# Column tiles of 363, 363 and 362 in place of 512, 512 and 64, and eight conditioning rounds woven into the first normalisation

## The chip, the cores and the metric

The kernel runs on all 8 cores of one Trainium2 chip (two dies, cores 0 to 3 and 4 to 7). Every core runs the same program on its own share of the tokens, and no core talks to another. The metric is the device time of the slowest core, in microseconds (us). On a core five engines work side by side, each with its own queue in strict order: PE (TensorE, the matmuls), ACT (ScalarE), DVE (VectorE), POOL (GpSimd) and SP (SyncE); the last two only issue transfers here, apart from some setup. 16 DMA engines carry all transfers of a core.

## The reference, cut to what matters

One decoder layer over 8,192 prompt tokens and 512 sample tokens, width 2048:

```
mod  = silu(c) @ w_ada + b_ada                     # 6 vectors of 2048 per conditioning row
h    = rms(x, g_mix) * (1 + sc_m) + sh_m
b_gate, c_gate, hc, u, v, ga, gb = split(h @ w_in)
z    = c_gate * hc;  conv = sum(w_conv[k] * zfull[:, k:k+s]);  ya = b_gate * conv
u = gelu(u);  v = rms(gelu(v), g_v);  yb = u * (tril(w_sg) @ v + b_sg)
x    = x + gt_m * ((sigmoid(ga) * (ya @ w_pa) + sigmoid(gb) * (yb @ w_pb)) @ w_out)
h2   = rms(x, g_ffn) * (1 + sc_f) + sh_f
x    = x + gt_f * ((silu(h2 @ w_gate) * (h2 @ w_up)) @ w_ffn_out)
y    = rms(x, g_final)
```

The weights arrive in fp32 and are cast to bf16 by the transfer that loads them.

## The kernel before, in words

**Tokens.** A core holds 1024 prompt tokens and 64 sample tokens, together T = 1088 columns, and for the convolution 2 more columns from the half before. Activations lie with the channel on the partition and the token along the row (xnT, hT, ya, yb, merged, x1, h2T, actb), so a matmul streams tokens.

**Matmul groups.** `mm_group` (L490) computes 128 output channels for all tokens: for each of `nk` blocks of 128 input channels (a k-step) it issues three matmuls with the same weight block, over the column tiles of `TT` (L27): 512, 512 and 64 columns, each into a PSUM bank of its own. The third has 66 columns in the convolution's first two groups (the 2 extra tokens). Two sets of three banks alternate (`next_set`). A group counts as one operation: those that read its result wait for its last matmul. ACT or DVE then evict the three banks, one instruction each.

**Weights.** `PanelStream` (L250 on) keeps a ring of four panels of 1 MB (16 x 128 rows by 256 columns, in bf16). POOL issues the load of the next panel when the group that used its slot has ended (`release`). Four loads go out at the start; the order of the panels is the order of their use.

**The conditioning.** `ada_round` (L406) uses two panels of w_ada: 16 matmuls of 256 columns for each, an ACT copy of the result (modtok), four small transposes, and a DVE add into modT. After round 7 DVE forms a1, the scale of the first normalisation. There are 24 rounds; 8 run before anything else, one more behind every third panel later on (`ada_tick`).

**The first stretch.** SP issues, in this order: the small inputs; three element-wise loads of w_conv, each of which waits for the one before; the mask, w_sg, the convolution's state; 64 tiny loads of w_sg into the block matrix (L396), each of which waits for the one before, since their destinations overlap as the scheduler sees them; and then the nine chunks of x, two of them in flight. Each chunk of 128 tokens is normalised (L445 to L457): ACT squares and sums, DVE takes the reciprocal and scales, PE transposes 16 blocks in four lots, ACT and DVE copy two lots each into xnT. When all nine are through and a1 is there, ACT and DVE form hT (L459 to L465), 16 rows of channels, and the first matmul group needs all of them.

**Then** come the groups of the convolution branch, v, u, the gates with w_pa and w_pb, w_out, a second normalisation, the FFN in three blocks, and the last normalisation.

**The scheduler** (`Sched`) keeps the program's order on every engine and adds waits from the overlap of address ranges. So an engine that waits holds back all that stands behind it in its queue.

Of the kernel before, what the change touches and what calls it, by code (L numbers as in the profile page):

```python
# [10 lines left out]
ALU = mybir.AluOpType  # L11
# [3 lines left out]
KC = 16  # L15
TP = 1024
TS = 64
T = TP + TS
# [5 lines left out]
NFF = DFF // 128  # L24
EPS = 1e-6
IN_COLS = 9216
TT = [(0, 512), (512, 512), (1024, 64)]  # L27
ENGS = ["pe", "act", "dve", "pool", "sp"]
STAGE = int(os.environ.get("KSTAGE", "9"))
DEBUG = int(os.environ.get("KDEBUG", "0"))  # L30
# [268 lines left out]
def build_nc():  # L299
# [25 lines left out]
    with contextlib.ExitStack() as st:  # L325
# [21 lines left out]
        def construct(S, PSt):  # L347
# [81 lines left out]
                while ada_state[0] < 24:  # L429
                    ada_round()  # L430

            for _ in range(8):
                ada_round()

            xnT = V(R2, 0, F32, [KC, TH])
            hT = V(R1, 0, BF16, [KC, TH])
            xt = [V(R1, 34880 + i * 8192, F32, [D]) for i in range(2)]
# [2 lines left out]
            for c in range(9):  # L440
                rows = 128 if c < 8 else TS + 2
                src = I["xp"][c * 128:(c + 1) * 128, :] if c < 8 else I["xsh"][:, :]
                xt_c = xt[c % 2][0:rows]
                xn_c = xn[c % 2][0:rows]
                S.dma("sp", xt_c, src, "xt%d" % (c % 2))  # L445
                S.act(xn_c, xt_c, AF.Square, accum_out=ss[0:rows, c:c + 1])
                S.act(sd[0:rows, c:c + 1], ss[0:rows, c:c + 1], AF.Sqrt, bias=EPS, scale=1.0 / D)
                S.recip(rstd[0:rows, c:c + 1], sd[0:rows, c:c + 1])
                S.ts(xn_c, xt_c, rstd[0:rows, c:c + 1], None, ALU.mult)
                for q in range(4):  # L450
                    b = bank_ctr[0] % 6
                    bank_ctr[0] += 1
                    S.transposes([(PS[:, b, kk * 128:kk * 128 + rows], xn_c[:, (4 * q + kk) * 128:(4 * q + kk + 1) * 128])
                                  for kk in range(4)], ident)
                    src_ps = PS[:, b, :].rearrange("p (k t) -> p k t", t=128)[:, :, 0:rows]
                    dst = xnT[:, 4 * q:4 * q + 4, c * 128:c * 128 + rows]
                    S.copy("act" if q % 2 == 0 else "dve", dst, src_ps)  # L457
            a1 = C["a1"]
            for k in range(KC):  # L459
                S.act(hT[:, k, 0:TP], xnT[:, k, 0:TP], AF.Identity, bias=modT[:, k, 0:1], scale=a1[:, k, 0:1])  # L460
# [26 lines left out]
                    S.dma("sp", O["dbg"][:, 4096:4096 + 1090], dbgt[:, 0:1090], "o_dbg3")  # L487
                return

            def mm_group(bset, pan, i, rhs_fn, nk, ncols=(512, 512, 64), tag=""):  # L490
                lst = []
                for k in range(nk):
                    for t in range(3):
                        lst.append((PS[:, bset[t], 0:ncols[t]], pan[:, k, i * 128:(i + 1) * 128], rhs_fn(k, t, ncols[t]),
                                    k == 0, k == nk - 1))
                S.mms(lst, tag=tag)

            def rhs_h(buf):
                return lambda k, t, n: buf[:, k, TT[t][0]:TT[t][0] + n]

# [18 lines left out]
            for hf in range(2):  # L519
                S.copy("act", zbuf[:, :, 1026:1122].rearrange("p j (b s) -> p j b s", s=6)[:, :, :, 0:2],  # L520
                       C["scT"][:, 4 * hf:4 * hf + 4, :].rearrange("p j (b k) -> p j b k", k=2))
                for which in range(3):
                    colbase = [1024, 2048, 0][which] + hf * 512
                    for pi in range(2):
                        pan = PSt.acquire(I["w_in"], 0, KC, colbase + pi * 256, 256)
                        for i in range(2):
                            jj = 2 * pi + i
                            j = 4 * hf + jj
                            bset = next_set()
                            n2 = 66 if which < 2 else 64  # L530
                            mm_group(bset, pan, i, rhs_h(hT), KC, (512, 512, n2), tag="A%d_%d" % (which, j))
                            p0, p1, p2 = (PS[:, bset[0], :], PS[:, bset[1], :], PS[:, bset[2], :])
                            if which == 0:
                                S.copy("act", zbuf[:, jj, 2:514], p0)
                                S.copy("act", zbuf[:, jj, 514:1026], p1)
                                S.copy("act", zs_view(jj)[:, :, 2:6], p2[:, 0:64].rearrange("p (b s) -> p b s", s=4))
                                S.copy("act", zbuf[:, jj, 0:2], p2[:, 64:66])
                            elif which == 1:
                                S.tt(zbuf[:, jj, 2:514], p0, zbuf[:, jj, 2:514], ALU.mult)
                                S.tt(zbuf[:, jj, 514:1026], p1, zbuf[:, jj, 514:1026], ALU.mult)  # L540
                                S.tt(zs_view(jj)[:, :, 2:6], p2[:, 0:64].rearrange("p (b s) -> p b s", s=4),
                                     zs_view(jj)[:, :, 2:6], ALU.mult)
                                S.stt(zbuf[:, jj, 0:2], p2[:, 64:66], C["hmaskB"][:, 0:1], zbuf[:, jj, 0:2], ALU.mult, ALU.mult)
# [12 lines left out]
                                S.copy("act", cso[:, j * 128:(j + 1) * 128], PS[0:34, 7, 0:128])  # L556
                            else:
                                S.tt(ya[:, j, 0:512], p0, convb[:, jj, 0:512], ALU.mult)
                                S.tt(ya[:, j, 512:1024], p1, convb[:, jj, 512:1024], ALU.mult)
                                S.tt(ya[:, j, 1024:T], p2[:, 0:64], convb[:, jj, 1024:T], ALU.mult)  # L560
# [33 lines left out]
            for pu in range(4):  # L594
                pan = PSt.acquire(I["w_in"], 0, KC, 3072 + pu * 256, 256)
                for i in range(2):
# [14 lines left out]
                    lst.append((o, ones1[0:1, :], bsg_s[0:1, g, :, :], False, True))  # L611
                    S.mms(lst, tag="sp%d" % g)
                    for t in range(3):
                        o0, n = TT[t]
# [60 lines left out]
            for m in range(KC):  # L675
                if m % 2 == 0:
# [7 lines left out]
                lst.append((PS[:, bset[2], 256:256 + TS], xs[0:TS, 8, :]))  # L684
# [5 lines left out]
                S.stt(x1[:, m, 0:512], PS[:, bset[0], :], gt1[:, m, 0:1], xT[:, 0:512], ALU.mult, ALU.add)  # L690
                S.stt(x1[:, m, 512:1024], PS[:, bset[1], :], gt1[:, m, 0:1], xT[:, 512:1024], ALU.mult, ALU.add)
                S.tt(tmp64[:].rearrange("p (b s) -> p b s", s=4), PS[:, bset[2], 0:TS].rearrange("p (b s) -> p b s", s=4),
                     gt1[:, m, 1:17].unsqueeze(2).broadcast_to([128, NB, 4]), ALU.mult)
                S.tt(x1[:, m, TP:T], tmp64[:], PS[:, bset[2], 256:256 + TS], ALU.add)
                if m == 0:
                    S.act(acc, x1[:, m, :], AF.Square)
                else:
# [39 lines left out]
            for (j0, j1) in [(0, 16), (16, 32), (32, 44)]:  # L737
# [17 lines left out]
                for mp in range(8):  # L755
                    pan = PSt.acquire(I["w_ffn_out"], j0 * 128, nk, mp * 256, 256)
                    for i in range(2):
                        m = 2 * mp + i
                        bset = next_set()
                        mm_group(bset, pan, i, rhs_y(actb), nk, tag="fo%d_%d" % (j0, m))  # L760
                        S.stt(x1[:, m, 0:512], PS[:, bset[0], :], gt2[:, m, 0:1], x1[:, m, 0:512], ALU.mult, ALU.add)
                        S.stt(x1[:, m, 512:1024], PS[:, bset[1], :], gt2[:, m, 0:1], x1[:, m, 512:1024], ALU.mult, ALU.add)
                        t64 = tmp64[:].rearrange("p (b s) -> p b s", s=4)
                        S.tt(t64, PS[:, bset[2], 0:TS].rearrange("p (b s) -> p b s", s=4),
                             gt2[:, m, 1:17].unsqueeze(2).broadcast_to([128, NB, 4]), ALU.mult)
                        S.tt(x1[:, m, TP:T], x1[:, m, TP:T], tmp64[:], ALU.add)
                    PSt.release()
# [98 lines left out]
```

How the kernel before makes its waits and increments, by code:

```python
                def _f(eng):  # L139
                    waited = {}
                    for op in sched.ops[ename]:
                        for d in op.deps:
                            if d.is_dma:
                                key, val, sem = ("d", d.dsem), 16 * d.dcount, dsem[d.dsem]
                            else:
                                key, val, sem = ("e", d.eng), d.event, esem[d.eng]
                            if waited.get(key, 0) >= val:
                                continue
                            waited[key] = val
                            eng.wait_ge(sem, val)
                        ins = op.fn(eng)
                        if op.is_dma:
                            ins.then_inc(dsem[op.dsem], 16)
                        elif op.needs_inc:
                            ins.then_inc(esem[ename], 1)
                    if ename == "sp":
                        for n, c in sched.dma_counts.items():
                            eng.wait_ge(dsem[n], 16 * c)
```

## Time and profile before

| | us |
|---|---|
| median of 2 runs | 2654.84 (2644.24 to 2665.45) |
| profiled execution | 2433.39 |
| its span on the slowest core (core 0) | 2431.9 |
| spans of the eight cores | 2407.4 to 2431.9 |

PE is busy for 84% of the span, DVE for 18%, ACT for 12%, POOL for 8%. The span begins with about 358 us before the first large matmul group, and what follows is nearly all matmuls. The profiled execution is one execution; it is shorter than the two runs of the table, and all rows below are from it.

### The profile page before, as it was taken

The numbers are of one execution on the slowest core, as the hardware profiler recorded it, in microseconds if no ns is written. First come the engines' busy times: TensorE is split into PE (matmuls) and PEld (weight loads), VectorE is DVE, ScalarE is ACT, GpSimd is POOL, SyncE is SP. The second block draws the span as 40 slices with busy tenths as digits, with TensorE's granted clock in tenths as the row PEclk, the third lists the DMA queues.
The fourth block names the chain that finished last, engine by engine and source line by source line (L and its number), as shares of the span: only waits on it lengthen the run. The fifth ranks groups of instructions, "written<-read, shape, count | busy, mean of one in ns | idle before, by whom it ended". The sixth has DMA issues, their size and how long they took to land.

```text
span 2431.9 us, 31891 instructions; the slowest of 8 cores (2407.4 to 2431.9 us)
## 1 busy us (share of the span) xinstructions
PE 2034.9 (84%) x13076; PEld 1073.3 (44%) x13076; DVE 442.1 (18%) x899; ACT 299.0 (12%) x635; POOL 199.7 (8%) x190
## 2 busy tenths in 40 slices
PE   2330239989899999999999399999999999999995
PEld 1220224446755444454455144444444444444444
DVE  0000232221110111111233500002200112100134
ACT  0000351011310111001122410000000000000004
POOL 2110000001000111111100000000000000000000
PEclk8665559999978999999999699999999999999996
DMA  9990315687824797999976245555555555555533
GB/s 115 128 117 0 121 35 65 88 109 92 103 47 60 93 115 90 126 114 116 126 130 118 35 56 75 76 72 69 70 70 70 70 70 70 69 70 70 83 40 147
DMA packets 374905, 206.24 MB, mean 85 GB/s; under 512 B 13559, under 2 KB 372055, under 8 KB 372442
## 3 DMA queue, kind: packets, MB, share of 16 engines
q0 software_dynamic: 342784, 174.07, 57.6%
q1 hardware_dynamic: 31981, 30.15, 4.4%
q8 instruction: 106, 1.74, 0.3%
q14 instruction: 34, 0.28, 0.0%
HBM read 368.43 MB, written 9.84 MB: 156 GB/s over the span
## 4 chain that ended last, share of the span: by engine, by line
PE 79%; DMA 11%; ACT 4%; DVE 3%; issue 2%; SPq 1%; POOL 0%; DVEq 0%; ACTq 0%; POOLq 0%
PE PS L215 76%; DMA R<-w_sg 7%; ACT R L182 3%; PE PS L229 3%; DMA wconvT<-w_conv 2%; DVE R L185 2%; DMA ring<-w_in 2%; SPq L237 1%; DVE R L195 1%; SPq L235 1%; DVE R L189 0%; ACT modtok L200 0%; DMA R<-xp 0%; POOL ring L237 0%; ACT L182 0%
## 5 line engine op out<-in xcount | busy, mean ns | idle before, releaser
L215 PE MATMUL PS<-R,ring 128*128 128x512 bf16 (+2 forms) x10944 | 1725.1, 321 | 56.7 <-ACT R L182 36.0
L215 PEld LDWEIGHTS PS<-R,ring 128*128 128x128 bf16 x10944 | 828.3, 99 | 943.9 <-issue 98.2
L229 PE MATMUL PS<-ident,R 128*128 128x128 f32 (+5 forms) x456 | 80.7, 343 | 198.0 <-DVE R L195 135.5
L185 DVE TENSOR_TENSOR R<-PS,R 128x512 f32<-128x512 f32 (+3 forms) x216 | 102.2, 529 | 512.6 <-PE PS L215 508.3
L215 PE MATMUL PS<-ring,csilT 128*18 128x256 bf16 x768 | 112.5, 315 | 71.7 <-DMA ring<-w_ada 71.2
L185 DVE TENSOR_TENSOR R<-PS,MISC 128x512 bf16<-128x512 f32 x132 | 62.5, 529 | 590.2 <-PE PS L215 590.2
L229 PEld LDWEIGHTS PS<-ident,R 128*128 128x128 f32 (+5 forms) x456 | 69.3, 183 | 210.0 <-issue 207.6
L182 ACT ACTIVATE MISC<-PS 128x512 f32<-128x512 f32 x132 | 52.9, 474 | 821.6 <-PE PS L215 821.6
L182 ACT ACTIVATE R<-PS 128x512 f32<-128x512 f32 (+5 forms) x192 | 82.8, 479 | 560.1 <-PE PS L215 445.6
L189 DVE SCALAR_TENSOR_TENSOR R<-PS,modT,R 128x512 f32<-128x512 f32 x128 | 90.2, 746 | 314.2 <-PE PS L215 314.2
L215 PEld LDWEIGHTS PS<-ring,csilT 128*18 128x18 bf16 x768 | 77.4, 104 | 103.3 <-issue 78.1
L237 POOL DMA_DIRECT2D ring<-w_ffn_in x44 | 50.2, 1142 | 652.3 <-PE PS L215 652.3
L237 POOL DMA_DIRECT2D ring<-w_ada x48 | 55.0, 1147 | 553.0 <-PE PS L215 540.0
L237 POOL DMA_DIRECT2D ring<-w_in x36 | 41.1, 1141 | 411.9 <-PE PS L215 411.9
L182 ACT ACTIVATE R<-R 128x1088 f32<-128x1088 f32 (+5 forms) x35 | 46.2, 1321 | 207.2 <-DVE R L185 108.2
L215 PE MATMUL PS<-ring,R 128*128 128x256 bf16 (+1 forms) x576 | 63.9, 273 | 0.0
L185 DVE TENSOR_TENSOR modT<-PS,bT 128x72 f32<-128x72 f32 x24 | 5.6, 233 | 301.9 <-PE PS L229 301.9
L215 PEld LDWEIGHTS PS<-ring,R 128*128 128x128 bf16 (+1 forms) x576 | 56.4, 99 | 7.0 <-issue 1.2
L237 POOL DMA_DIRECT2D ring<-w_ffn_out x24 | 26.3, 1097 | 319.5 <-PE PS L215 319.5
L200 ACT COPY R<-PS 128x512 f32<-128x512 f32 (+3 forms) x90 | 39.1, 484 | 103.2 <-PE PS L215 54.5
L200 ACT COPY modtok<-PS 18x512 f32<-18x512 f32 x24 | 13.8, 574 | 281.2 <-PE PS L215 281.2
L185 DVE TENSOR_TENSOR R<-R 128x1088 bf16<-128x1088 f32 (+1 forms) x31 | 40.1, 1293 | 22.0 <-ACT R L182 20.4
(65 smaller groups left out, 366.4 us busy)
## 6 DMA issues: line engine op xcount, KB each, us to landing
ring<-w_ada POOLq DMA_DIRECT2D x48, 1024.0 KB, 18.4
ring<-w_ffn_in POOLq DMA_DIRECT2D x44, 1024.0 KB, 9.0
ring<-w_in POOLq DMA_DIRECT2D x36, 1024.0 KB, 11.9
ring<-w_ffn_out POOLq DMA_DIRECT2D x16, 1024.0 KB, 9.2
R<-xp SPq DMA_DIRECT2D x8, 1024.0 KB, 5.1
R<-xp SPq DMA_DIRECT2D x16, 512.0 KB, 5.2
ring<-w_out POOLq DMA_DIRECT2D x8, 1024.0 KB, 11.5
yp<-R SPq DMA_DIRECT2D x8, 1024.0 KB, 3.9
```

The costliest lines, as they stand in the source:

```text
L182: return self.add("act", lambda e: e.activation(out=out, in_=in_, func=func, **kw), rd, wr, tag=tag)
L185: return self.add("dve", lambda e: e.tensor_tensor(out=out, in0=in0, in1=in1, op=op), [in0, in1], [out], tag=tag)
L189: return self.add("dve", lambda e: e.scalar_tensor_tensor(out=out, in0=in0, scalar=scalar, in1=in1, op0=op0, op1=op1), rd, [out], tag=tag)
L195: return self.add("dve", lambda e: e.tensor_scalar(out=out, in0=in0, scalar1=s1, scalar2=None, op0=op0), rd, [out], tag=tag)
L200: return self.add("act", lambda e: e.copy(out=out, in_=in_), [in_], [out], tag=tag)
L215: ins = e.matmul(o, lhsT=l, rhs=r, start=s0, stop=s1)
L229: ins = e.transpose(out=o, in_=i, identity=ident[0:k, 0:k])
L235: f = lambda e: e.dma_start(out=out, in_=in_, allow_slow_non_contiguous=True)
L237: f = lambda e: e.dma_start(out=out, in_=in_)
```

## The change

Two things are edited.

**Column tiles.** `TT` becomes 363, 363 and 362 columns (364 in the convolution's first two groups). The evictions follow. Where prompt and sample columns are evicted in one form, there are still three instructions. Where they differ, the third bank now holds 298 prompt columns and 64 sample columns, and one instruction more evicts it: an ACT copy or a DVE multiply in the convolution branch, a DVE multiply-add in w_out and in the FFN's last product. The spatial product of the u branch keeps 512, 512 and 64 (`TTSP`).

**Rounds.** The eight rounds before the first normalisation are taken away from there. One of them now stands behind each of the first eight chunks.

```diff
-TT = [(0, 512), (512, 512), (1024, 64)]
+TT = [(0, 363), (363, 363), (726, 362)]
+TTSP = [(0, 512), (512, 512), (1024, 64)]
...
-            for _ in range(8):
-                ada_round()
-
...
                     S.copy("act" if q % 2 == 0 else "dve", dst, src_ps)
+                if c < 8:
+                    ada_round()
...
-            def mm_group(bset, pan, i, rhs_fn, nk, ncols=(512, 512, 64), tag=""):
+            def mm_group(bset, pan, i, rhs_fn, nk, ncols=(363, 363, 362), tag=""):
...
-                            n2 = 66 if which < 2 else 64
-                            mm_group(bset, pan, i, rhs_h(hT), KC, (512, 512, n2), tag="A%d_%d" % (which, j))
+                            n2 = 364 if which < 2 else 362
+                            mm_group(bset, pan, i, rhs_h(hT), KC, (363, 363, n2), tag="A%d_%d" % (which, j))
...
-                                S.tt(zbuf[:, jj, 2:514], p0, zbuf[:, jj, 2:514], ALU.mult)
-                                S.tt(zbuf[:, jj, 514:1026], p1, zbuf[:, jj, 514:1026], ALU.mult)
-                                S.tt(zs_view(jj)[:, :, 2:6], p2[:, 0:64].rearrange("p (b s) -> p b s", s=4),
+                                S.tt(zbuf[:, jj, 2:365], p0[:, 0:363], zbuf[:, jj, 2:365], ALU.mult)
+                                S.tt(zbuf[:, jj, 365:728], p1[:, 0:363], zbuf[:, jj, 365:728], ALU.mult)
+                                S.tt(zbuf[:, jj, 728:1026], p2[:, 0:298], zbuf[:, jj, 728:1026], ALU.mult)
+                                S.tt(zs_view(jj)[:, :, 2:6], p2[:, 298:362].rearrange("p (b s) -> p b s", s=4),
...
-                        S.stt(x1[:, m, 0:512], PS[:, bset[0], :], gt2[:, m, 0:1], x1[:, m, 0:512], ALU.mult, ALU.add)
-                        S.stt(x1[:, m, 512:1024], PS[:, bset[1], :], gt2[:, m, 0:1], x1[:, m, 512:1024], ALU.mult, ALU.add)
+                        S.stt(x1[:, m, 0:363], PS[:, bset[0], 0:363], gt2[:, m, 0:1], x1[:, m, 0:363], ALU.mult, ALU.add)
+                        S.stt(x1[:, m, 363:726], PS[:, bset[1], 0:363], gt2[:, m, 0:1], x1[:, m, 363:726], ALU.mult, ALU.add)
+                        S.stt(x1[:, m, 726:TP], PS[:, bset[2], 0:298], gt2[:, m, 0:1], x1[:, m, 726:TP], ALU.mult, ALU.add)
```

The order on PE in the first stretch, before, from the last of the eight rounds on (PS<-ring,csilT are the matmuls of a round, PS<-ident,modtok its transposes, PS<-ident,R the transposes of x, 16 for each chunk, PS<-ident,MISC those of w_sg and of the convolution's state):

```order
L215 MATMUL PS<-ring,csilT 18x256 x32
L229 MATMUL PS<-ident,modtok 128x18 x4
L229 MATMUL PS<-ident,R 128x128 x128
L229 MATMUL PS<-ident,R 128x66 x16
L229 MATMUL PS<-ident,MISC 128x128 x8
L229 MATMUL PS<-ident,MISC 128x32 x8
```

and now, from the start (the first row is a setup transpose):

```order
L230 MATMUL PS<-ident,bnat 128x96
L230 MATMUL PS<-ident,R 128x128 x16
L216 MATMUL PS<-ring,csilT 18x256 x32
L230 MATMUL PS<-ident,modtok 128x18 x4
L230 MATMUL PS<-ident,R 128x128 x16
L216 MATMUL PS<-ring,csilT 18x256 x32
```

A round's matmuls stood at the head of PE's queue; now the first round stands behind the transposes of the first chunk of x, and the transposes of each later chunk stand behind a round.

The order on ACT in the same stretch, before, with what each instruction waits for (d_xt0 and d_xt1 are the loads of x):

```order
L182 ACTIVATE R<-R 18x2048 [waits d_p_c]
L200 COPY modtok<-PS 18x512 [waits e_pe]
L200 COPY modtok<-PS 18x512 [waits e_pe,e_act] x7
L182 ACTIVATE R,ss<-R 128x2048 [waits d_xt0]
L182 ACTIVATE sd<-ss 128x1 [waits e_act]
L200 COPY R<-PS 128x4x128 [waits e_pe] x2
L182 ACTIVATE R,ss<-R 128x2048 [waits d_xt1]
```

and now:

```order
L183 ACTIVATE R<-R 18x2048 [waits d_p_c]
L183 ACTIVATE R,ss<-R 128x2048 [waits d_xt0]
L183 ACTIVATE sd<-ss 128x1 [waits e_act]
L201 COPY R<-PS 128x4x128 [waits e_pe] x2
L201 COPY modtok<-PS 18x512 [waits e_pe]
L183 ACTIVATE R,ss<-R 128x2048 [waits d_xt1]
```

The copy of a round's result now stands between the chunks, so ACT can't square the next chunk before that round's matmuls have ended. The orders of SP and POOL are the same in both kernels.

## Rows read from the trace of the kernel before

**Rows 1.** Spans and mean granted TensorE clock of the cores.

```profile
core 0: 2431.9 us, clock 0.912
core 6: 2407.4 us, clock 0.912
```

**Rows 2.** The page's 40 slices (60.8 us each): PE, granted clock, DMA.

```profile
PE   2330239989899999999999399999999999999995
PEclk8665559999978999999999699999999999999996
DMA  9990315687824797999976245555555555555533
```

**Rows 3.** Stretches: us, busy time of each engine, granted clock, DMA share, GB/s.

```profile
3.00:170.00 167.00, 58.41 (x305) 36.43 (x305) 3.25 (x12) 7.78 (x10) 25.34 (x29) 0.72 1.18 127
170.00:256.00 86.00, 0.00 (x0) 0.00 (x0) 0.00 (x0) 0.00 (x0) 0.00 (x0) 0.50 0.08 9
256.00:332.00 76.00, 32.52 (x152) 29.42 (x152) 25.13 (x37) 32.12 (x49) 0.00 (x0) 0.59 0.35 118
1404.00:1630.00 226.00, 226.00 (x1472) 109.94 (x1471) 21.32 (x45) 20.13 (x49) 17.11 (x15) 1.00 0.52 68
```

**Rows 4.** PE in order of time, the rounds: start us, us, what, idle before.

```profile
40.05 3.35 PE L215 MATMUL PS<-ring,csilT 128*18 128x256 bf16 x16 [4.31 <-DMA ring<-w_ada]
52.76 3.57 PE L215 MATMUL PS<-ring,csilT 128*18 128x256 bf16 x16 [9.36 <-DMA ring<-w_ada]
...
159.11 3.55 PE L215 MATMUL PS<-ring,csilT 128*18 128x256 bf16 x16 [4.92 <-DMA ring<-w_ada]
163.64 0.39 PE L229 MATMUL PS<-ident,modtok 18*128 18x18 f32 x4 [0.98 <-ACT modtok L200]
```

**Rows 5.** The chain that ended last, in order of time: start us, us, what.

```profile
23.71 28.96 DMA wconvT<-w_conv
52.75 17.59 DMA wconvT<-w_conv
...
75.58 9.62 SPq L237
85.23 10.97 DMA R<-w_sg
...
180.45 1.30 DMA R<-w_sg
...
253.33 2.69 DMA R<-w_sg
256.38 5.88 DMA R<-xp
```

**Rows 6.** In order of time, the chunks of x and the way into the groups.

```profile
262.34 1.91 ACT L182 ACTIVATE R<-R 128x2048 f32<-128x2048 f32 x1 [98.96 <-DMA R<-xp]
267.72 3.65 PE L229 MATMUL PS<-ident,R 128*128 128x128 f32 x16 [103.69 <-DVE R L195]
271.09 1.91 ACT L182 ACTIVATE R<-R 128x2048 f32<-128x2048 f32 x1
...
324.11 1.91 ACT L182 ACTIVATE R<-R 66x2048 f32<-66x2048 f32 x1
330.23 22.67 ACT L182 ACTIVATE R<-R,modT,a 128x1024 bf16<-128x1024 f32 x32
```

**Rows 7.** DMA queue of SP over 256 to 360 us: packets, MB, share.

```profile
q1 hardware_dynamic: 1547, 9.46, 26.4%
```

**Rows 8.** Pieces of the chain that hold matmul groups: start us, us, what.

```profile
357.98 40.43 PE PS L215 x240
1393.86 238.21 PE PS L215 x1536
```

**Rows 9.** Forms of instructions: count, busy us, mean ns, idle before.

```profile
L215 PE MATMUL PS<-R,ring 128*128 128x64 bf16 x3392 | 656.7, 194 | 0.0
L215 PE MATMUL PS<-R,ring 128*128 128x66 bf16 x256 | 50.6, 198 | 0.0
L215 PEld LDWEIGHTS PS<-R,ring 128*128 128x128 bf16 x10944 | 828.3, 99 | 943.9 <-issue 98.2
L185 DVE TENSOR_TENSOR tmp<-PS,modT 128x64 f32<-128x64 f32 x64 | 13.7, 215 | 0.0
```

**Rows 10.** PE's waits for the convolution's small transposes: us in total, times, longest.

```profile
PE PS L229 <- ACT R L200: 17.2, 8, 2.4
```

More of the change, by code:

```diff
@@ L529, in construct @@
                             bset = next_set()
-                            n2 = 66 if which < 2 else 64
-                            mm_group(bset, pan, i, rhs_h(hT), KC, (512, 512, n2), tag="A%d_%d" % (which, j))
+                            n2 = 364 if which < 2 else 362
+                            mm_group(bset, pan, i, rhs_h(hT), KC, (363, 363, n2), tag="A%d_%d" % (which, j))
                             p0, p1, p2 = (PS[:, bset[0], :], PS[:, bset[1], :], PS[:, bset[2], :])
                             if which == 0:
[L534 to L537, printed above, removed]
+                                S.copy("act", zbuf[:, jj, 2:365], p0[:, 0:363])
+                                S.copy("act", zbuf[:, jj, 365:728], p1[:, 0:363])
+                                S.copy("act", zbuf[:, jj, 728:1026], p2[:, 0:298])
+                                S.copy("act", zs_view(jj)[:, :, 2:6], p2[:, 298:362].rearrange("p (b s) -> p b s", s=4))
+                                S.copy("act", zbuf[:, jj, 0:2], p2[:, 362:364])
@@ L542, in construct @@
+                                S.tt(zbuf[:, jj, 728:1026], p2[:, 0:298], zbuf[:, jj, 728:1026], ALU.mult)
+                                S.tt(zs_view(jj)[:, :, 2:6], p2[:, 298:362].rearrange("p (b s) -> p b s", s=4),
                                      zs_view(jj)[:, :, 2:6], ALU.mult)
-                                S.stt(zbuf[:, jj, 0:2], p2[:, 64:66], C["hmaskB"][:, 0:1], zbuf[:, jj, 0:2], ALU.mult, ALU.mult)
+                                S.stt(zbuf[:, jj, 0:2], p2[:, 362:364], C["hmaskB"][:, 0:1], zbuf[:, jj, 0:2], ALU.mult, ALU.mult)
@@ L557, in construct @@
                             else:
-                                S.tt(ya[:, j, 0:512], p0, convb[:, jj, 0:512], ALU.mult)
-                                S.tt(ya[:, j, 512:1024], p1, convb[:, jj, 512:1024], ALU.mult)
-                                S.tt(ya[:, j, 1024:T], p2[:, 0:64], convb[:, jj, 1024:T], ALU.mult)
+                                for t in range(3):
+                                    o0, n = TT[t]
+                                    S.tt(ya[:, j, o0:o0 + n], PS[:, bset[t], 0:n], convb[:, jj, o0:o0 + n], ALU.mult)
                         PSt.release()
@@ L613, in construct @@
                     for t in range(3):
-                        o0, n = TT[t]
+                        o0, n = TTSP[t]
                         S.tt(yb[:, g, o0:o0 + n], PS[:, sset[t], 0:n], gu[:, g % 2, o0:o0 + n], ALU.mult)
@@ L683, in construct @@
                 lst = [(PS[:, 6 + c // 4, (c % 4) * 128:(c % 4 + 1) * 128], xs[:, c, :]) for c in range(8)]
-                lst.append((PS[:, bset[2], 256:256 + TS], xs[0:TS, 8, :]))
+                lst.append((PS[:, bset[2], 384:384 + TS], xs[0:TS, 8, :]))
                 S.transposes(lst, ident, tag="xT%d" % m)
@@ L689, in construct @@
                 mm_group(bset, pan, i, rhs_y(merged), KC, tag="out%d" % m)
-                S.stt(x1[:, m, 0:512], PS[:, bset[0], :], gt1[:, m, 0:1], xT[:, 0:512], ALU.mult, ALU.add)
-                S.stt(x1[:, m, 512:1024], PS[:, bset[1], :], gt1[:, m, 0:1], xT[:, 512:1024], ALU.mult, ALU.add)
-                S.tt(tmp64[:].rearrange("p (b s) -> p b s", s=4), PS[:, bset[2], 0:TS].rearrange("p (b s) -> p b s", s=4),
+                S.stt(x1[:, m, 0:363], PS[:, bset[0], 0:363], gt1[:, m, 0:1], xT[:, 0:363], ALU.mult, ALU.add)
+                S.stt(x1[:, m, 363:726], PS[:, bset[1], 0:363], gt1[:, m, 0:1], xT[:, 363:726], ALU.mult, ALU.add)
+                S.stt(x1[:, m, 726:TP], PS[:, bset[2], 0:298], gt1[:, m, 0:1], xT[:, 726:TP], ALU.mult, ALU.add)
+                S.tt(tmp64[:].rearrange("p (b s) -> p b s", s=4), PS[:, bset[2], 298:362].rearrange("p (b s) -> p b s", s=4),
                      gt1[:, m, 1:17].unsqueeze(2).broadcast_to([128, NB, 4]), ALU.mult)
-                S.tt(x1[:, m, TP:T], tmp64[:], PS[:, bset[2], 256:256 + TS], ALU.add)
+                S.tt(x1[:, m, TP:T], tmp64[:], PS[:, bset[2], 384:384 + TS], ALU.add)
                 if m == 0:
@@ L760, in construct @@
                         mm_group(bset, pan, i, rhs_y(actb), nk, tag="fo%d_%d" % (j0, m))
-                        S.stt(x1[:, m, 0:512], PS[:, bset[0], :], gt2[:, m, 0:1], x1[:, m, 0:512], ALU.mult, ALU.add)
-                        S.stt(x1[:, m, 512:1024], PS[:, bset[1], :], gt2[:, m, 0:1], x1[:, m, 512:1024], ALU.mult, ALU.add)
+                        S.stt(x1[:, m, 0:363], PS[:, bset[0], 0:363], gt2[:, m, 0:1], x1[:, m, 0:363], ALU.mult, ALU.add)
+                        S.stt(x1[:, m, 363:726], PS[:, bset[1], 0:363], gt2[:, m, 0:1], x1[:, m, 363:726], ALU.mult, ALU.add)
+                        S.stt(x1[:, m, 726:TP], PS[:, bset[2], 0:298], gt2[:, m, 0:1], x1[:, m, 726:TP], ALU.mult, ALU.add)
                         t64 = tmp64[:].rearrange("p (b s) -> p b s", s=4)
-                        S.tt(t64, PS[:, bset[2], 0:TS].rearrange("p (b s) -> p b s", s=4),
+                        S.tt(t64, PS[:, bset[2], 298:362].rearrange("p (b s) -> p b s", s=4),
                              gt2[:, m, 1:17].unsqueeze(2).broadcast_to([128, NB, 4]), ALU.mult)
```

## The prediction

> **What bounds the kernel now.** First the spans by core: core 0 is the slowest, 24.5 us behind core 6, at the same granted clock [rows 1]. So the time is that of core 0, and all sums are made there. Then the slices: PE is at nine tenths or more from the seventh slice on, but for one dip in the middle and the last slices; before that it is nearly empty [rows 2]. The kernel has a first stretch of some 358 us that is no matmul work, and a long one that is.
>
> The first stretch, by windows [rows 3]: to 170 us the DMA engines are full (share 1.18), since POOL feeds panels of w_ada as fast as slots come free. From 170 to 256 us no engine works at all and the DMA share is 0.08. Then x is normalised. The chain of waits tells what the kernel waits for in the hole [rows 5]: SP's tiny loads of w_sg, each behind the one before. 13 of the 64 are issued from 85.23 to 180.45 us, 7.3 us each, under the panels' traffic; the other 51 take the 75.9 us from there to 256.38, 1.49 us each, on idle DMA engines. Only then is x asked for.
>
> The long stretch: a window in the FFN holds 1472 matmuls in 226.00 us at full clock, PE busy all the time [rows 3]. That is 1472 / 3 = 490.7 k-steps of 460.6 ns. A k-step streams 1088 columns, 453.3 ns at 2.4 GHz. **So only 7.3 ns of a k-step are anything but streaming.**
>
> **The tiles.** There are 3392 + 256 = 3648 k-steps [rows 9]. Their three matmuls become equal; the columns and the count stay. If the 7.3 ns are a fixed price per matmul (2.4 ns each), nothing is gained. If they all come from the short tile, at most 3648 x 7.3 = 26.6 us are. I take 0: a weight load lasts 99 ns [rows 9], far longer than the short tile's 26.7 ns of streaming, and yet does not show behind it; three of them (297 ns) fit below the 460.6. The Trainium skill, "TensorE: Matmul & The Clock Gate", section "LDWEIGHTS (loading the stationary operand)", puts a load of 128 columns at 107 ns, which by itself would leave about 80 ns open behind a 64-column tile, and 292 us over all k-steps would be there to gain. The trace does not agree: 453.3 + 80 is 533 ns, and the step takes 460.6. By that page the sum would be 2352 us.
>
> Below zero: the middle tile now starts at element 363 of a bf16 row, an odd one, and no matmul of this trace streams from an odd start. The bounds are no cost and, should it be read at half rate, 151 ns per k-step, 552 us. I take no cost, as for all starts seen (0, 512, 1024); the rest is a rival.
>
> The extra evictions: 64 on DVE in w_out and the FFN, 8 more there and 8 on ACT in the convolution. The price of a small one is 215 ns [rows 9]. Beside a group of 16 k-steps (7.4 us) with DVE busy 21.32 of 226 us [rows 3] they cost nothing; were DVE full, 64 x 0.215 = 14 us. On the path they lie where PE waits for the eviction: the eight small transposes of the convolution, behind which PE stands idle for 17.2 us in all [rows 10]. 8 x 0.1 to 0.215 us, with a few stage ends: **1 us** (0 to 2).
>
> **The rounds.** Eight rounds move behind SP's list, since a round now stands behind a chunk of x on PE and ACT. Two things follow, and they pull against each other.
>
> *x comes earlier.* Four panels still load at once; the fourth is there by 52.76 us [rows 4]. The other twelve are asked for only when rounds run, after x. So from about 53 us SP has the DMA engines to itself. The first w_conv load lands at 23.71 + 28.96 = 52.7 us [rows 5], as before. Two more took 17.59 us each under load; idle, the nearest row is a tiny w_sg load, 1.30 us, and with 32 times the elements I take 3 us each (1.3 to 17.6). From there to the first tiny load it was 14.9 us (70.34 to 85.23), 9.62 of it an issue that was held; I take 4 (1 to 14.9). Then 64 loads of 1.49 us: 95.4. x is issued at 52.7 + 6 + 4 + 95.4 = **158 us, not 256.38**. The Trainium skill, "DMA: Bandwidth & Descriptors", section "Queues, rings and completion order", says that a DMA engine serves its queues by turns, a packet each; by that the tiny loads would wait for a turn behind panel packets and not when these are gone. The trace agrees: 7.3 us against 1.49.
>
> *The rounds come later.* x lands 5.96 us after its issue (256.38 to 262.34), and the transposes of chunk 0 end 9.03 us later (267.72 + 3.65) [rows 6]: round 0 starts at 173 us. Its first half takes 3.57 us at the slow clock [rows 4], and POOL issues the fifth panel at about 178. Twelve panels remain. Between the third panel's use (40.05) and the sixteenth's (159.11) 13 panels came, 9.16 us each, with the DMA engines full [rows 4]: 12 x 9.16 = 110 us. The chunks 2 to 8 share the engines: SP's queue took 26.4% of 104 us for about 9 chunks [rows 7], 3.05 us each, 6.5 x 3.05 = 20 us. The last panel is there at 178 + 130 = 308 us. By PE and ACT alone a round would take 7.57 us for the chunk (271.09 to 324.11, seven of them), 7.1 for 32 matmuls and 0.8 for the copy, 15.5 us, against 20 and more by the DMA engines. So the **transfers set the pace**, and the serial order of PE and ACT hides behind them.
>
> From the last panel: 4.5 us to the end of the round (159.11 to its transposes at 163.64) [rows 4]; then chunk 8, from its square to the first row of hT 6.1 us (324.11 to 330.23); from there to the first group 27.75 us (330.23 to 357.98) [rows 6, 8]. 308 + 4.5 + 6.1 + 27.75 = **346 us, against 357.98: 12 us earlier**. The four panels behind the rounds are issued with the last two rounds and land before that.
>
> The bounds of this term: by PE and ACT alone the eight rounds end sooner, 173 + 7 x 15.5 + 7.9 + 6.1 + 27.75 = 323, 35 us earlier. If x came no earlier than 256.38, the start would be 98 us later than in my sum, 444: 86 us later than before.
>
> **Sum:** -12 + 1 + 0 = -11 us: 2433.4 to 2422 on the profiled execution. That one lies 8.3% below the median of the two runs, and no view shows why. The terms are transfers in the first stretch, and I carry them over in us: 2654.84 - 11 = **2644 us**.
>
> **The rivals.** Two per cent (53 us) is about what a measurement of this kernel can tell from no change.
>
> 1. *x stays late.* The tiny loads might be slow for another reason than the panels, or the first four panels and w_conv might drag on. It decides when x is issued after 158 + 11 = 169 us for no gain, and after 222 us for over 2%. At the old 256 us: 2644 + 98 = 2742, slower. Against it speak the 51 loads at 1.49 us; for it, that the stretch from 23.71 to 85.23 us is priced by far rows. 0.10.
> 2. *The odd start is slow.* 53 us are 14.6 ns for each of the 3648 middle tiles, a tenth of their 151 ns. At half rate 3196. Nothing in the trace speaks for or against. 0.05.
> 3. *Both gains are whole.* Panels keep up with PE (-35) and the 7.3 ns go away (-26.6): 2654.84 - 61.6 + 1 = 2594, faster by 2.3%. The panels' 9.16 us speak against the one, the hidden weight loads against the other. 0.12.
> 4. *The short tile hides no weight load in the timed runs.* Something makes those 9% longer than the profiled one. If there the 99 ns load stands open behind the short tile's 26.7, 72 ns x 3648 = 264 us come back: 2380. In the profile such a step would last 525 ns, not 460.6. 0.05.
>
> **Forecast** 0.68: within 2%, some us to either side of 2644; it holds the case that nothing but noise is seen. So faster 0.17 (rivals 3 and 4), same 0.68, slower 0.15 (1 and 2). The range goes down to rival 3, 2594, and up to 2690, where x is late by nearly half of rival 1; rivals 2, 4 and the rest of 1 lie outside.
>
> **What would show it.** The profile of the changed kernel should show x issued near 158 us, tiny w_sg loads of 1.5 us from about 63 us on, rounds 18 to 21 us apart that wait for ring<-w_ada, full DMA engines from 178 to past 300 us, and the first group near 346. In the FFN, three matmuls in 460 ns and no idle PE. It is wrong if x comes after 200 us, if the rounds wait for ACT and not for panels, or if a k-step moves by more than 8 ns.

## The result and the profile after

The changed kernel takes 2443.05 us (median of 11 runs, 2440.2 at the lowest); the kernel before, timed beside it, 2432.13 us (median of 10). The ratio is 1.0054, with a 95% interval of 1.0039 to 1.0069: some 13 us slower. The two runs shown ahead of the prediction lay in a disturbed state that lengthens some executions of any kernel, so the level to compare with is 2432 us, which the profiled execution of before (2433.4 us) already had. The profiled execution after took 2445.31 us.

Spans and clocks of the cores, to set beside [rows 1], then three lines of the page's 40 slices (now 61.1 us each), to set beside [rows 2]:

```profile
core 0: 2443.9 us, clock 0.938
...
core 4: 2416.8 us, clock 0.945
```

```profile
PE   0025458989899999999997299999999999999995
PEclk9996679999888999999999599999999999999996
DMA  8049926867653997999766055555555555455533
```

Core 0 is again the slowest, and its span is 12.0 us longer. On PE the rounds no longer fill the first slices, the matmul groups begin earlier, and the dip in the middle is deeper. The mean granted clock rose from 0.912 to 0.938, and yet the time grew: the clock rose in a stretch where PE has little to do (next fence, 3 to 170 us: 1.00 where [rows 3] have 0.72, with PE busy for 10.87 us).

The same stretches as in [rows 3], in the same columns:

```profile
3.00:170.00 167.00, 10.87 (x69) 8.83 (x69) 3.81 (x8) 10.54 (x12) 9.38 (x15) 1.00 0.37 50
170.00:256.00 86.00, 42.18 (x240) 32.82 (x240) 14.99 (x24) 16.61 (x26) 10.29 (x9) 0.69 1.17 176
256.00:332.00 76.00, 27.74 (x156) 20.66 (x156) 17.90 (x51) 33.73 (x50) 5.72 (x5) 0.59 0.80 104
...
1404.00:1630.00 226.00, 226.00 (x1455) 141.34 (x1454) 21.29 (x45) 18.76 (x48) 17.14 (x15) 1.00 0.52 67
```

The hole of 170 to 256 us is filled (DMA share 1.17 for 0.08). The last line is the surprise: PE is as busy as before, but does 1455 matmuls in the 226 us that held 1472.

The chain that ended last, to set beside [rows 5, 8] (start us, us, what):

```profile
22.61 23.07 DMA wconvT<-w_conv
45.76 2.92 DMA wconvT<-w_conv
50.91 4.81 DMA R<-w_sg
...
144.37 2.70 DMA R<-w_sg
147.42 5.76 DMA R<-xp
...
179.32 39.64 DMA ring<-w_ada
...
223.34 34.50 DMA ring<-w_ada
...
262.64 32.20 DMA ring<-w_ada
...
1190.85 9.29 PE PS L216 x48
...
1335.67 1.28 ACT L183
...
1392.53 241.05 PE PS L216 x1536
...
2389.49 1.95 PE PS L230 x16
```

and the same places of the chain before, as far as [rows 8] do not have them:

```profile
1215.81 7.53 PE PS L215 x48
...
1357.98 1.28 ACT L182
...
2377.18 1.95 PE PS L229 x16
```

PE in order of time, the woven rounds, to set beside [rows 4]; the last row is the first group:

```profile
162.22 4.69 PE L216 MATMUL PS<-ring,csilT 128*18 128x256 bf16 x32
...
199.70 3.57 PE L216 MATMUL PS<-ring,csilT 128*18 128x256 bf16 x16 [10.06 <-DMA ring<-w_ada]
...
294.98 3.57 PE L216 MATMUL PS<-ring,csilT 128*18 128x256 bf16 x16 [1.68 <-DMA ring<-w_ada]
...
333.26 1.98 PE L216 MATMUL PS<-R,ring 128*128 128x363 bf16 x6 [2.60 <-issue]
```

x is asked for at 147.42 us instead of 256.38, the rounds wait for panels, and the first group starts at 333.26 instead of 357.98. **So the first stretch gains 24.7 us.** On core 0 the account then runs: 24.7 us ahead at the first group; 25.0 ahead at the first w_out group (1190.85 against 1215.81); 22.3 ahead at the start of the second normalisation's ACT work (1335.67 against 1357.98); **1.3 ahead at the FFN** (1392.53 against 1393.86); **12.3 behind at the final transposes** (2389.49 against 2377.18). Two places gave the gain back: the second normalisation, 21.0 us, and the FFN, 13.6. The w_out groups add 2.7.

### The second normalisation

The timeline of the first rows of its apply loop, before and then after (start us, us, engine, what, idle before):

```profile
1363.12 1.41 DVE L185 TENSOR_TENSOR R<-PS,R 128x512 f32<-128x512 f32 x3
1364.50 1.24 ACT L182 ACTIVATE R<-R,modT,a 128x1024 bf16<-128x1024 f32 x1 [0.75 <-DVE R L185]
1364.64 0.23 DVE L185 TENSOR_TENSOR R<-R,a 128x64 f32<-128x64 f32 x1
...
1365.11 1.41 DVE L185 TENSOR_TENSOR R<-PS,R 128x512 f32<-128x512 f32 x3
```

```profile
1342.02 1.41 DVE L186 TENSOR_TENSOR R<-PS,R 128x363 f32<-128x363 f32 x3
1343.82 1.24 ACT L183 ACTIVATE R<-R,modT,a 128x1024 bf16<-128x1024 f32 x1 [2.38 <-DVE R L186]
1345.16 0.23 DVE L186 TENSOR_TENSOR R<-R,a 128x64 f32<-128x64 f32 x1 [1.73 <-ACT R L183]
...
1345.64 1.41 DVE L186 TENSOR_TENSOR R<-PS,R 128x363 f32<-128x363 f32 x3
```

Per row, three DVE multiplies write a row of 1088 columns, ACT reads its columns 0 to 1023 and DVE its 64 sample columns. Durations are the same. Before, DVE's sample multiply starts 0.14 us after ACT's and runs beside it; after, it stands idle for 1.73 us until ACT has ended. Rows follow each other every 1.99 us before, and every 3.62 here (3.3 in the middle of the loop); 16 rows of some 1.3 us more make the 21 us.

The cause lies in the third tile. It was the 64 sample columns alone; now one multiply writes 726 to 1087, on both sides of column 1024. The scheduler keeps its dependences by written ranges: ACT's read of 0 to 1023 counts as a reader of that whole range, so DVE's next write in it (the sample multiply, columns 1024 to 1087) waits for ACT. No byte is shared. The wait stands in the instruction order and could have been read there ahead of the run: the 128x64 multiply waits for DVE before, for DVE and ACT after.

### The k-step

The forms of the matmuls, to set beside [rows 9] (count, busy us, mean ns, idle before):

```profile
L216 PE MATMUL PS<-R,ring 128*128 128x363 bf16 x7296 | 1729.4, 321 | 74.6 <-DVE R L186 65.3 <-DMA ring<-w_in 3.7 <-issue 3.2
L216 PE MATMUL PS<-R,ring 128*128 128x362 bf16 x3392 | 1085.7, 320 | 0.0
```

Matmuls overlap in the records, so these means tell no pace, and one goes by starts. From the start of a matmul to the start of the next, in the mean over the FFN at full clock: before 216.7, 215.8 and 28.3 ns (460.8 a k-step); after 153.3, 157.4 and 156.0 (466.7). 363 columns at 2.4 GHz are 151.25 ns. The first tile takes 2.1 more than its columns. The two whose moving operand (the streamed tokens) starts at byte 726 and 1452 of its row take 6.2 and 5.2 more.

### The profile page after: what moved, and what is told of

Read it like the earlier page. It is cut to its first block, busy times and chain, and to the rows that moved or that the text cites. A ratio compares the mean times of both kernels' runs of the same rounds, so it can differ in the third digit from the quotient of the medians.

```text
span 2443.9 us, 32061 instructions; the slowest of 8 cores (2416.8 to 2443.9 us)
## 1 busy us (share of the span) xinstructions
PE 2042.1 (84%) x13076; PEld 1314.8 (54%) x13076; DVE 450.0 (18%) x971; ACT 299.6 (12%) x643; POOL 200.0 (8%) x190
## 4 chain that ended last, share of the span: by engine, by line
PE 80%; DMA 10%; ACT 4%; DVE 2%; issue 2%; SPq 1%; POOL 0%; DVEq 0%; ACTq 0%; POOLq 0%
PE PS L216 78%; DMA ring<-w_ada 4%; DMA R<-w_sg 4%; ACT R L183 3%; PE PS L230 2%; DVE R L186 2%; DMA wconvT<-w_conv 1%; DMA ring<-w_in 1%; SPq L236 0%; DVE R L190 0%; ACT modtok L201 0%; DMA R<-xp 0%; DVE R L196 0%; POOL ring L238 0%; ACT L183 0%
## 5 line engine op out<-in xcount | busy, mean ns | idle before, releaser
L216 PE MATMUL PS<-R,ring 128*128 128x363 bf16 (+2 forms) x10944 | 1743.6, 321 | 74.6 <-DVE R L186 65.3
L216 PEld LDWEIGHTS PS<-R,ring 128*128 128x128 bf16 x10944 | 1073.1, 98 | 732.5 <-issue 100.1
L186 DVE TENSOR_TENSOR R<-PS,R 128x363 f32<-128x363 f32 (+5 forms) x224 | 102.7, 515 | 508.7 <-PE PS L216 504.6
L186 DVE TENSOR_TENSOR R<-PS,MISC 128x363 bf16<-128x363 f32 x132 | 62.5, 530 | 597.4 <-PE PS L216 597.4
L190 DVE SCALAR_TENSOR_TENSOR R<-PS,modT,R 128x363 f32<-128x363 f32 (+1 forms) x192 | 98.2, 567 | 314.7 <-PE PS L216 314.7
L183 ACT ACTIVATE MISC<-PS 128x363 f32<-128x363 f32 x132 | 52.9, 473 | 834.3 <-PE PS L216 834.3
L183 ACT ACTIVATE R<-PS 128x363 f32<-128x363 f32 (+5 forms) x192 | 82.8, 479 | 556.9 <-PE PS L216 441.7
L216 PE MATMUL PS<-ring,csilT 128*18 128x256 bf16 x768 | 103.5, 299 | 36.7 <-DMA ring<-w_ada 36.7
L201 ACT COPY R<-PS 128x512 f32<-128x512 f32 (+6 forms) x98 | 39.7, 461 | 101.6 <-PE PS L216 53.9
L183 ACT ACTIVATE R<-R,modT,a 128x1024 bf16<-128x1024 f32 (+1 forms) x48 | 42.5, 949 | 32.6 <-DVE R L186 32.6
L186 DVE TENSOR_TENSOR R<-R 128x1088 bf16<-128x1088 f32 (+1 forms) x31 | 40.1, 1293 | 22.3 <-ACT R L183 20.6
```

The source lines that it names most:

```text
L183: return self.add("act", lambda e: e.activation(out=out, in_=in_, func=func, **kw), rd, wr, tag=tag)
L186: return self.add("dve", lambda e: e.tensor_tensor(out=out, in0=in0, in1=in1, op=op), [in0, in1], [out], tag=tag)
L190: return self.add("dve", lambda e: e.scalar_tensor_tensor(out=out, in0=in0, scalar=scalar, in1=in1, op0=op0, op1=op1), rd, [out], tag=tag)
L201: return self.add("act", lambda e: e.copy(out=out, in_=in_), [in_], [out], tag=tag)
L216: ins = e.matmul(o, lhsT=l, rhs=r, start=s0, stop=s1)
```

## The experiments

Theory: three effects that add up, the weave (-25 us), the straddling tile in the second normalisation (+21), and tile starts off some byte boundary in the FFN (+13 to 15). Rivals: the weave costs something later; equal tiles are slower as such; only an odd start is slow. The first four runs shared a chip and its runs of before (2438.64 us); e5 to e8 shared another (2439.2), and e9 and e10 runs of before of their own (2438.71). In what follows the normalisation is the time from the start of the last w_out matmul to the first FFN matmul (41.9 us before, 63.0 in the changed kernel), and the FFN that from its first matmul to the start of its last (982.1 and 995.8 on core 0).

**e1_weave.** The kernel before with the rounds woven and nothing else:

```diff
-            for _ in range(8):
-                ada_round()
...
+                if c < 8:
+                    ada_round()
```

> Only the rounds move; the column tiles stay 512, 512 and 64. Theory (three separate effects: the first stretch 24.7 us shorter, the second normalisation 21 us longer, the k-steps of the FFN and of w_out 6.5 ns longer each): the first group starts near 333 us, a row of the second normalisation takes 1.99 us, an FFN k-step 460.6 ns, and the time is 2432 - 25 = 2407 us. Rival (the time won at the start is lost again in waits for panels before the second normalisation): 2425 to 2432 us, with more waits for w_in than before.

2422.12 us, ratio 0.9931 (0.9908 to 0.9955): 16.5 us faster, where 25 were expected. The normalisation takes 42.3 us and the FFN 982 to 986, as before, and the first group starts at 316 to 329 us on the eight cores (before 345 to 358). But the slowest core is now core 1: from its first group to its last w_out group it takes 1009.6 us (984.4 before), so that it starts the FFN no earlier than before (1377.74 us for 1377.57). Its wait for panels of w_in there, of which core 1 had none before:

```profile
PE PS L215 <- DMA ring<-w_in: 20.5, 6, 6.7
```

The weave is a gain, and about a third of it is missing from the time: in this execution the core that waits longest for w_in panels is the slowest. Which core is slowest differs from one execution to the next.

**e2_tiles.** The kernel before with the tiles of the change and the old place of the rounds:

```diff
-TT = [(0, 512), (512, 512), (1024, 64)]
+TT = [(0, 363), (363, 363), (726, 362)]
+TTSP = [(0, 512), (512, 512), (1024, 64)]
```

(and the evictions that follow from it, as in the change)

> Only the column tiles change; the rounds stay at the head. Theory: first group near 358 us as before, 21 us more in the second normalisation, 13.6 us more in the FFN, about 2 more in w_out and the tail: 2432 + 37 = 2469 us. Rival (the tiles cost only beside the moved rounds, through another supply of panels): near 2432 us.

2473.24 us, ratio 1.0136 (1.0115 to 1.0156): 34.6 us slower, normalisation 62.8 us, FFN 995.6. As expected. The two parts add up to 34.6 - 16.5 = 18 us, near the 13 of the whole change.

**e3_split.** The change, its third multiply in the second normalisation cut at column 1024:

```diff
-                for t in range(3):
+                for t in range(2):
...
+                o0 = TT[2][0]
+                S.tt(tx[:, o0:TP], PS[:, s_out[2], 0:TP - o0], x1[:, k, o0:TP], ALU.mult)
+                S.tt(tx[:, TP:T], PS[:, s_out[2], TP - o0:T - o0], x1[:, k, TP:T], ALU.mult)
```

> The changed kernel, but in the second normalisation the third tile is written by two multiplies, 726 to 1024 and 1024 to 1088. Theory (the scheduler books a reader to the whole range that one instruction wrote, so the multiply of the sample columns waits for ACT's read of the prompt columns): a row goes from 3.3 us back to about 2.1 us, 16 x 1.2 = 19 us less, 2443 - 19 = 2424 us. Rival (DVE itself is slower on odd starts or on PSUM banks that hold 363 columns): a row stays at 3.3 us and the time at 2443 us.

2433.7 us, ratio 0.9982 (0.9965 to 0.9998); by the ratios (1.0054 - 0.9982, of 2438.64) 18 us less than the change. The normalisation is back at 43.5 us, with one DVE instruction more per row, and a row at 2.06 us. The same place on its slowest core:

```profile
1343.28 1.48 DVE L186 TENSOR_TENSOR R<-PS,R 128x363 f32<-128x363 f32 x4 [4.10 <-ACT PS L183]
1344.72 1.24 ACT L183 ACTIVATE R<-R,modT,a 128x1024 bf16<-128x1024 f32 x1 [0.89 <-DVE R L186]
1344.87 0.23 DVE L186 TENSOR_TENSOR R<-R,a 128x64 f32<-128x64 f32 x1
```

The sample multiply again starts beside ACT's, with no idle time. That the straddling write made the wait is shown; the odd starts and the banks of 363 columns are still there.

**e4_t368.** The change with three nearly equal tiles, but starting on multiples of 16 bytes (736 and 1456):

```diff
-TT = [(0, 363), (363, 363), (726, 362)]
+TT = [(0, 368), (368, 360), (728, 360)]
```

> The changed kernel with tiles of 368, 360 and 360 columns, whose starts (0, 368, 728) are multiples of 8 elements, 16 bytes. Theory (a matmul whose moving operand starts off a multiple of 16 bytes takes some 4 ns more): an FFN k-step goes from 466.7 back to about 460 ns, 2112 x 6.5 = 14 us less in the FFN and 2 in w_out, 2443 - 16 = 2427 us; the second normalisation stays at 3.3 us per row. Rival A (three equal tiles of some 360 columns leave the weight load open): 466.7 ns and 2443 us. Rival B (only an odd start is slow): also 460 ns; it is told apart by another pair of starts.

2439.35 us, ratio 0.9993 (0.998 to 1.0006): about 15 us less than the change, with the normalisation still at 63.2 us (its third tile straddles column 1024 too). The FFN takes 982 to 986 us, as before. The window of 1430 to 1630 us, in the FFN, of before, after and e4:

```profile
1430.00:1630.00 200.00, 200.00 (x1303) 97.29 (x1302) 18.47 (x39) 16.83 (x42) 14.83 (x13) 1.00 0.54 70
```

```profile
1430.00:1630.00 200.00, 200.00 (x1288) 125.07 (x1287) 18.45 (x39) 16.82 (x42) 14.86 (x13) 1.00 0.52 68
```

```profile
1430.00:1630.00 200.00, 200.00 (x1304) 127.40 (x1302) 18.45 (x39) 16.82 (x42) 14.83 (x13) 1.00 0.54 70
```

3 x 200 us by the count gives k-steps of 460.5, 465.8 and 460.1 ns; by starts over the whole FFN they are 460.8, 466.7 and 460.8. Equal tiles are as fast as 512, 512, 64, and no faster.

**e5_t364** (tiles 364, 364, 360: even starts, bytes 728 and 1456, the first off 16 bytes and the second on) and **e6_t506** (506, 506, 76: unequal again, bytes 1012 and 2024, both off), one execution each (2458.52 and 2467.08 us), for the FFN's pace alone:

```diff
-TT = [(0, 363), (363, 363), (726, 362)]
+TT = [(0, 364), (364, 364), (728, 360)]
```

```diff
-TT = [(0, 363), (363, 363), (726, 362)]
+TT = [(0, 506), (506, 506), (1012, 76)]
```

> The changed kernel with tiles of 364, 364 and 360 columns: the second starts at element 364 (728 bytes, even, off a multiple of 16), the third at 728 (1456 bytes, a multiple of 16). Theory (off 16 bytes costs some 4 ns per matmul): in the FFN the start-to-start time of the second tile is 4 ns above that of the first, that of the third is not; 2112 k-steps are 8 us shorter than in the changed kernel. Rival (only an odd start is slow): all three tiles stream alike, and the FFN takes 982 us as before the change.

> The changed kernel with unequal tiles again, 506, 506 and 76 columns, starting at 0, 506 and 1012 (1012 and 2024 bytes, both off a multiple of 16). Theory (the start alone costs): an FFN k-step takes 460.6 + 2 x 4 = 468 ns, the FFN some 995 us, as with three equal tiles. Rival (it is equal tiles near 363 columns that cost, whatever their start): 460.6 ns and 982 us.

The same window of e5 and of e6:

```profile
1430.00:1630.00 200.00, 200.00 (x1297) 126.47 (x1296) 19.83 (x42) 15.63 (x39) 16.00 (x14) 1.00 0.56 73
```

```profile
1430.00:1630.00 200.00, 200.00 (x1291) 99.29 (x1290) 19.00 (x40) 16.08 (x41) 15.15 (x14) 1.00 0.52 68
```

That is 462.6 and 464.8 ns by the count. Start to start e5 has 153.3, 158.3, 151.7: its second tile alone, at 728 bytes, takes 6.6 ns over its 151.7 of streaming, though the start is even. e6 has 212.5, 216.2, 36.8; 506 columns are 210.8 and 76 are 31.7, so both displaced tiles take 5.1 to 5.4 over, where its first takes 1.7. The shape is not the cause, the start is: multiples of 2, 4 or 8 bytes that are none of 16 (726; 1452 and 1012; 728 and 2024) were all slow, and starts on 16 were fast in all of these.

**e7_pitch.** If so, the kernel before has slow k-steps of its own: rows of hT are 2180 bytes apart, so that only every fourth starts on 16 bytes. Its groups on hT show it. Start to start in ns, from about 366 us on, four k-steps a line, before and then e7; the third line is e7 again, from 441 us on:

```
221, 218, 33, 218, 219, 32, 218, 220, 33, 215, 215, 29
221, 215, 29, 215, 216, 29, 221, 215, 29, 215, 216, 29
216, 216, 29, 216, 216, 28, 217, 216, 28, 217, 216, 28
```

Before, three k-steps of 472, 469 and 471 ns follow one of 459. The edit makes the pitch 2192 bytes:

```diff
-            hT = V(R1, 0, BF16, [KC, TH])
+            hT = V(R1, 0, BF16, [KC, TH + 6])
```

> The kernel before with rows of hT padded from 1090 to 1096 elements (2180 to 2192 bytes), and nothing else. With 2180 bytes only every fourth k-step of the groups that stream hT starts on a multiple of 16 bytes. Theory: all their k-steps now take about 461 ns in place of about 469 in three of four: 1024 k-steps x 3/4 x 8 ns = 6 us at most, part of it hidden by panel waits; 2432 to 2436 us where the kernel before takes 2438 on that chip. Rival (the start has no price of its own): no k-step changes, ratio 1.000.

In the second line nearly all starts are at the fast pace: 465 and 460 ns in turn, 462.5 in the mean of such groups for 467.3 before. Its 221 ns in every other k-step are not a matter of the row. They come only in the groups whose third tile has the 2 extra tokens, where they sometimes stand in two k-steps in a row; those groups are 1.5 to 1.9 ns a k-step above the groups without them before, in the changed kernel and in e7 alike. In the groups without them the third line holds for every row, whether it starts on a multiple of 32 bytes or 16 off it: 460.8 ns, the pace of the FFN, for 465.8 before. So the theory holds for the k-steps.

The time can't confirm it: the ratio is 1.0012 (0.9977 to 1.0047), known to some 8 us only, and 1024 k-steps by 5 ns are 5 us. The slow k-steps of before also say why the change costs little on hT: most starts there were off 16 bytes already, and a k-step goes from 465.8 to 467.0 ns (467.3 to 468.9 with the extra tokens). From the first group to w_out core 0 takes 857.6 us for 857.8.

**e8_early.** e1 with the first chunks of x at the head of SP's list, and the element-wise loads of w_conv and w_sg behind the last chunk:

```diff
+            load_x(0)
+            load_x(1)
...
-            wsg = I["w_sg"]
-            for b in range(NB):
...
+                if c + 2 < 9:
+                    load_x(c + 2)
...
+            wsg = I["w_sg"]
+            for b in range(NB):
```

> The kernel before with the rounds woven into the first normalisation, and x asked for at the head of SP's list; the element-wise loads of w_conv and the 64 tiny loads of w_sg stand behind x, and their consumer behind the convolution groups. Theory (in the changed kernel the first stretch waits for SP's list, then for panels at 9 us each): 16 panels and 9 chunks now load from the start, 16 x 9.2 + 26 = 173 us, then chunk 8 and hT, 34 us: the first group at about 205 us in place of 326, 120 us less than with the weave alone, about 2300 us. Rival (the chunks of x and the panels hold each other back, or the middle waits longer for panels): the first group after 250 us, or the middle some 20 us longer, 2330 us or more.

**2322.34 us, ratio 0.9466 (0.9421 to 0.9512): 5.3%, some 130 us, faster than before by the ratio** (117 by the medians of all runs), far better than both kernels. SP's issues on its slowest core:

```profile
11.31 4.55 SPq L237 DMA_DIRECT2D R<-xp  x2
...
43.50 86.83 SPq L237 DMA_DIRECT2D R<-xp  x6
...
185.86 68.75 SPq L235 DMA_DIRECT2D R<-w_sg  x30
```

x is asked for at 11.31 us. The tiny loads (the last line has the first 30 of them) run from 185.86 to 382.4 us, most of them beside the matmuls; the instruction that uses them runs at 445.7 us only, and nothing waits for them. The first group starts at 214.5 to 220.4 us on the eight cores. What bounds the weave is thus where x stands in SP's list. An early x without the weave was not run, so how the 130 us divide between the two is not shown; by the ratios of e1 and e8 the early x adds some 113 us to the weave. On this core the way from the first group to the last w_out group takes 1026.8 us; on core 3 it takes 979.1.

**e9_weave_late** and **e10_all.** Theory for that give-back: panels of w_ada, loaded for later rounds, delay those of w_in; with the last four rounds moved into the FFN the middle should shrink. e9 does it to e1, e10 to e8 (with e7's pitch):

```diff
-                if ada_div[0] % 3 == 0:
+                if ada_div[0] % 4 == 0 and ada_state[0] < 20:
...
-            ada_all()
+            while ada_state[0] < 20:
+                ada_round()
...
+                    if j0 == 0 and j >= 4:
+                        ada_round()
```

> The weave with the old tiles, and of the 16 later rounds the last four (their result is first used in the FFN's last product) run in the FFN's first block, the other twelve behind every fourth panel and not every third. Theory (part of what the weave wins at the start is given back between the first group and w_out, where panels come late on the slowest core: 1009.6 us there against 994.0 before): 8 of the 84 panels or so of that stretch leave it, the stretch takes 980 to 990 us on every core, waits for w_in go below 5 us, and the time is some 10 us below the weave's, 2412 us or less where the kernel before takes 2439. Rival (the stretch is long for another reason, such as the clock): no change against the weave, 2422 us.

> The early x and the weave, the old tiles, rows of hT of 1096 elements, and the last four rounds in the FFN as in the run beside it. Theory: the first group near 217 us, the stretch behind it 975 to 985 us on every core (no late panels, no start off 16 bytes), the second normalisation 42 us, the FFN 982 + 15: about 2275 us, 6.5% below the kernel before. Rival (with x and panels early the panels of the stretch come late all the same): 2310 us as with the early x alone.

2420.24 us, ratio 0.9928 (0.9906 to 0.9949), and 2311.68 us, 0.9468 (0.9437 to 0.9498): the same as e1 and e8. In e10's profile the way from the first group to the last w_out group did shrink to 955 to 976 us (979 to 1027 in e8), but the FFN grew from 982 to 986 us to between 1006 and 1016. Four rounds cost the FFN 24 to 34 us, and the time gains nothing, so the expected 2275 us fell. Whether it is the panels of w_ada that make those of w_in late was not told apart, and why they come late on some cores stays open.

## Why the prediction was wrong

The forecast was 11 us faster; the kernel is 13 slower. On core 0 of the profiled executions the 12.0 us are -24.7 in the first stretch, -0.3 up to w_out, +2.7 in w_out, +21.0 in the second normalisation, +13.6 in the FFN and -0.3 behind it. Two steps of the sum failed: the tiles were priced at nothing, and the second normalisation had no term. A third, the level to which the sum was added, put the whole range of 2594 to 2690 us above the measured time.

- **x comes earlier: right, and mis-sized by 11 us.** 158 us was predicted, 147.4 measured. The first w_conv load landed 7.0 us sooner (22.61 + 23.07): "as before" was taken from a row under the panels' traffic. The way from there to the tiny loads took 5.2 us and not 10. I counted two more w_conv loads; SP goes on without the third, as [rows 5] have it, and the second took 2.92 us, near the 3 of the sum. The 64 tiny loads took 96.5 where 95.4 stood.
- **The rounds: right in the sum.** The chain goes through panels of w_ada for 106 of the 132.8 us from the first round to the last panel (162.22 to 294.98; 135 predicted). From there to the first group it was 38.3 us, 38.35 predicted. The even pace was not right: rounds stand 10 to 26 us apart, not 18 to 21, and the DMA share is 0.80, not full, over 256 to 332 us. So the term came out at -24.7 us where I had -12, inside its bounds.
- **Extra evictions: right where they can be read.** PE waited 17.6 us for the small transposes, against 17.2 in [rows 10]; I had 1 us in all.
- **The tiles at no cost: failed.** "No cost, as for all starts seen (0, 512, 1024)" took three starts that are all multiples of 16 bytes as evidence for any start, though the rows of hT in the same trace start elsewhere and are slower there. The rival "odd start" looked at the right place, but oddness isn't the condition (e5's even start is slow too), and its price went by a half-rate read. The real one is small, 5.9 ns a k-step, and is paid 2112 times in the FFN (12.5 of the 13.6 us) and 256 times in w_out (1.5 of the 2.7). My alarm, a k-step that moves by more than 8 ns, was too wide to see a term larger than my whole forecast.
- **Hidden weight loads: right.** With all three tiles near 150 ns, e4's k-step is 460.8 ns by starts, as before: nothing was open behind the 64-column tile. By the formula that the Trainium skill gives for a weight load ("TensorE: Matmul & The Clock Gate", section "LDWEIGHTS (loading the stationary operand)"), 128 columns take an estimated 107 ns; taken by itself, that would have let e4 save some 80 ns a k-step. The trace shows no saving.
- **The second normalisation: missing.** It is the largest term against the change, +21 us, and my sum didn't hold it; e3 takes it out again. I priced the evictions that the new table of tiles multiplies, not the one other loop that reads that table and writes across a column where readers part. The added wait could be seen in the instruction order; I looked at the order of the rounds and the FFN only.
- **The level.** I moved the terms to the 2654.84 us of the two runs and remarked that no view showed why the profile lay 8.3% below. Beside the changed kernel the kernel before took 2432.13 us, so the profile had the level. With it the forecast would have been 2422, still on the wrong side of before.

## What to carry to other kernels

When a table of tile borders changes, go through every loop that uses it, not only the one that it is meant for, and ask for each write whether it now spans a border at which its readers part: a dependence that is kept by ranges turns that into a wait. Put the borders of a streamed bf16 operand on multiples of 16 bytes, and price a change of a few ns by its count before calling it nothing. And before weaving work around a late load, see what stands ahead of the load in its queue: the weave alone was worth 16.5 us, the weave with x moved up some 130.

## What the runs showed of the hardware

Where the moving operand of a bf16 matmul started off a multiple of 16 bytes, k-steps were longer at every tile length tried. By sums of starts in the FFN: 460.8 ns with no such start (512, 512, 64 and e4), 463.3 with one (e5), 465.5 with two in e6 and 466.7 with two in the change. So 2.4 to 3 ns for each, odd or even alike. A start 16 off a multiple of 32 cost nothing in e4 (byte 1456) nor on every other row of hT in e7 (460.8 ns in the groups without the 2 extra columns). Why the start matters is not shown.

Nearly all of the tiny loads of w_sg took 1.3 to 1.5 us each on idle DMA engines in the kernel after, over 50.91 to 147.42 us. In e8, beside panels, the first 30 took 2.3 us each (68.75 us) and all 64 took 3.1 (196.55 us), and there nothing waited for them.
